# Indexer keys as a split tile of their own, and values multiplied between the weighted inputs' chunks, in an 8-core encoder layer

**Profiler page.** How to read it: one execution, slowest core, us unless ns; L and a number is a source line. 1 busy time by engine, 2 the same in 40 slices (tenths; PEclk the granted TensorE clock), 3 DMA queues, 4 the chain that set the end, 5 groups by cost and what they waited for, 6 DMA issues and landing times.

```text
span 570.5 us, 7176 instructions; the slowest of 8 cores (562.4 to 570.5 us)
## 1 busy us (share of the span) xinstructions
PE 343.3 (60%) x2644; PEld 199.8 (35%) x2644; DVE 172.8 (30%) x296; ACT 85.1 (15%) x182; POOL 200.0 (35%) x145
## 2 busy tenths in 40 slices
PE   1799998999999998856756000000000466666587
PEld 1767867566889875632112000000000000000022
DVE  0900611130322842101000774777777100000011
ACT  2623234223323312100010000000000100000001
POOL 0884656405224630000000063679766423230000
PEclk9899998999999999988665555555555655555569
DMA  8999999969979989996999999999999999999993
GB/s 221 345 342 342 338 340 325 326 212 314 342 265 324 342 324 334 334 349 214 331 342 348 343 346 330 326 337 348 342 339 341 327 341 339 346 331 346 330 336 119
DMA packets 27204, 182.85 MB, mean 321 GB/s; under 512 B 3297, under 2 KB 3713, under 8 KB 6177
## 3 DMA queue, kind: packets, MB, share of 16 engines
q1 hardware_dynamic: 17666, 114.97, 59.6%
q0 software_dynamic: 9216, 67.11, 34.8%
q10 hardware_dynamic: 288, 0.31, 0.2%
HBM read 182.12 MB, written 0.26 MB: 320 GB/s over the span
## 4 chain that ended last, share of the span: by engine, by line
DMA 51%; PE 32%; DVE 7%; issue 5%; POOL 2%; ACT 2%; SPq 1%; DVEq 0%; ACTq 0%; POOLq 0%
DMA later<-in_u,expert_index 15%; DMA later<-in_v,expert_index 15%; DMA ring<-in_w_k 13%; DMA ring<-in_w_query 7%; PE bank L866 5%; PE bank L976 5%; PE bank L919 3%; PE bank L900 3%; PE bank L915 3%; PE bank L916 3%; PE bank L998 3%; DVE later L828 2%; PE bank L896 2%; POOL w_lo L376 1%; PE bank L1141 1%
## 5 line engine op out<-in xcount | busy, mean ns | idle before, releaser
L1141 PE MATMUL bank<-later,work 128*32 128x512 f32 x160 | 37.2, 1029 | 156.3 <-DVE work L833 131.9
L376 POOL TENSOR_TENSOR w_lo<-ring,w_hi 128x512 fp32r<-128x512 f32 x64 | 86.1, 1367 | 84.1 <-ACT w_hi L410 82.9
L866 PE MATMUL bank<-ring,own_t 128*32 128x512 f32 x448 | 65.4, 710 | 15.7 <-DMA ring<-in_w_query 13.3
L1141 PEld LDWEIGHTS bank<-later,work 128*32 128x32 f32 x160 | 4.8, 139 | 188.0 <-issue 188.0
L915 PE MATMUL bank<-x_hi,w_hi 128*128 128x256 f32 x256 | 67.1, 294 | 4.7 <-ACT w_hi L410 4.7
L916 PE MATMUL bank<-x_lo,w_hi 128*128 128x256 f32 x256 | 65.3, 287 | 0.0
L354 POOL DMA_INDIRECT later<-in_u,expert_index x20 | 36.2, 1809 | 82.0 <-DVE expert_index L817 59.9
L915 PEld LDWEIGHTS bank<-x_hi,w_hi 128*128 128x128 f32 x256 | 50.2, 196 | 7.2 <-issue 7.1
L828 DVE SCALAR_TENSOR_TENSOR later<-later,work 128x2048 f32<-128x2048 f32 x20 | 45.9, 2297 | 19.6 <-DMA later<-in_u,expert_index 19.2
L916 PEld LDWEIGHTS bank<-x_lo,w_hi 128*128 128x128 f32 x256 | 50.2, 196 | 0.1
L359 POOL TENSOR_TENSOR small<-small,const 128x8 f32<-128x8 f32 (+3 forms) x9 | 9.9, 1105 | 113.0 <-DVE small L570 99.3
(11 more groups left out here) (203 smaller groups left out, 344.5 us busy)
## 6 DMA issues: line engine op xcount, KB each, us to landing
ring<-in_w_k SPq DMA_DIRECT2D x16, 1024.0 KB, 16.4
ring<-in_w_q SPq DMA_DIRECT2D x16, 1024.0 KB, 21.9
ring<-in_w_query SPq DMA_DIRECT2D x16, 1024.0 KB, 18.6
ring<-in_w_out SPq DMA_DIRECT2D x15, 1024.0 KB, 18.0
ring<-in_w_v SPq DMA_DIRECT2D x10, 1024.0 KB, 14.8
ring<-in_w_gate SPq DMA_DIRECT2D x9, 1024.0 KB, 25.5
ring<-in_w_idx SPq DMA_DIRECT2D x16, 552.0 KB, 9.8
later<-in_w_v SPq DMA_DIRECT2D x5, 1024.0 KB, 13.0
```

Of the source, the lines that this page charges most:

```text
L376: nc.gpsimd.tensor_tensor(WL[:, u, :], w, WH[:, u, :].bitcast(F32), ALU.subtract).then_inc(lo_ready, 1)
L866: ins = mm(blocks(bank, b), lhsT, w[:, BW * b:BW * (b + 1)], start=first, stop=last)
L1141: ins = mm(blocks(PEERBANK, b), DG[:, g, :], PICKED[pick_slot(n)][:, BW * b:BW * (b + 1)], start=g == 0, stop=g == PICKS - 1)
```

**Timings so far.**

- median of 3 timed runs: 574.6 us (572.15 to 596.77)
- the profiled execution: 572.1 us, span of its slowest core 570.5 us
- spans of the cores: 562.4 to 570.5 us, clock 0.752 to 0.761
- PE, PEld, DVE, ACT, POOL busy: 60%, 35%, 30%, 15%, 35%
- DMA: 182.85 MB, mean 321 GB/s
- one part of a key head (12 one-pass products, 128x256) in the chain: 1.44 us

**Computes.**

```python
hn = rms_norm(h, norm_mix[i])                       # 256 tokens x 2048
proj = hn @ w_in[i]
qa, ka, va, qb, kb, vb, qi, ki, wi = jnp.split(proj, offs, axis=-1)
# mixer A: heads 0 to 7, chunked attention with relative bias
# mixer B: heads 8 to 15, keys chosen by the indexer:
qi = partial_rope(qi.reshape(B, S, 16, 64), positions)
ki = partial_rope(ki[:, :, None, :], positions)[:, :, 0, :]     # one 64-wide key per token
logits = einsum('bqhi,bsi->bqhs', qib, k_idx) * 64 ** -0.5
score = einsum('bqh,bqhs->bqs', wb * 16 ** -0.5, relu(logits))  # top 64 keys of each query
h = h + concat([out_a, out_b]) @ w_out[i]
h = h + peer_ffn(rms_norm(h, norm_ffn[i]), ...)     # 8 heads x 16 rows of u and v per token
h = h + sigmoid(rms_norm(h, norm_ple[i]) @ ple_gate[i]) * (p[i] @ ple_proj[i])
```

**Change tried.** The 64 key columns leave the indexer tiles and become one tile `ki`, loaded behind the indexer's last tile and split like a key head, with a fourth product (low x low); its result lies on 64 partitions, so the fold goes. Head 10's split follows that of `ki`. The value tiles 8 to 15 are ordered 8, 12, 9, 13, ..., and three of the four pairs are multiplied inside `weighted_inputs(1)`, behind double chunks 3, 5 and 7; the tiles kept beside the ring are others.

```diff
 IH, IDIM = 16, 64
 IBW = IH * IDIM // B4
 IB = IBW + IH // B4
-IW = B4 * IB + IDIM
+IW = B4 * IB
 CH = 64
 TOPK = 64
 PN, PK = 128, 16
...
     if h in (10, 11):
         TILES.append(("k", h + 1))
     TILES += [("idx", k) for k in IDX_AFTER.get(h, ())]
+    if h == 9:
+        TILES.append(("ki", 0))
     TILES += [("v", t) for t in VA_AFTER.get(h, ())]
     TILES += [("out", k) for k in OUTA_AFTER.get(h, ())]
-TILES += [("v", t) for t in range(8, 16)]
+TILES += [("v", t + j) for j in range(4) for t in (8, 12)]
 TILES += [("out", k) for k in range(8, KC)]
 TILES += [("query", k) for k in range(KC)]
 TILES += [("gate", k) for k in range(KC)]
...
 POS = {tile: n for n, tile in enumerate(TILES)}
 LATE = [("gate", k) for k in range(RING + 2, KC)] + [("proj", 0), ("proj", 1)]
-BESIDE = [("v", 9)] + [("v", t) for t in range(11, 16)] + [("out", 8), ("gate", RING), ("gate", RING + 1)] + LATE
+BESIDE = [("v", t) for t in (12, 13, 10, 14, 11, 15)] + [("out", 8), ("gate", RING), ("gate", RING + 1)] + LATE
 IN_RING = [tile for tile in TILES if tile not in BESIDE]
 RING_POS = {tile: n for n, tile in enumerate(IN_RING)}
 CONST_COLS = {}
 _at = 0
-for _name, _w in (("ident", P), ("sum4", P), ("fold", Q), ("perm", P), ("iperm", IDIM), ("ifold", IDIM), ("freq", 1), ("ifreq", 1),
+for _name, _w in (("ident", P), ("sum4", P), ("fold", Q), ("perm", P), ("iperm", IDIM), ("freq", 1), ("ifreq", 1),
                   ("rank", PK), ("ones", 1), ("mhalf", 1)):
     CONST_COLS[_name] = slice(_at, _at + _w)
     _at += _w
...
             late = {("k", 5): (("pos", POSI[0:ROT, :]),),
                     ("k", 6): (("adm", ADM[0:Q, :]), ("bias", BIAS[:, :, :])),
                     ("k", 13): (("subk", SUBK[:, :, :]), ("ple", PLET[:, :, :]))}
-            width = {"idx": IW}
+            width = {"idx": IW, "ki": KC * IDIM}
             for kind, k in TILES:
                 if (kind, k) == ("out", 9):
                     sp.wait_ge(s_mm, 2)
                     load("gainf", GAINF, d["gainf"])
                 for name, dst in late.get((kind, k), ()):
                     load(name, dst, d[name])
-                if (kind, k) == ("v", 9):
+                if (kind, k) == ("v", 12):
                     sp.wait_ge(score_mm, 1)
-                if (kind, k) == ("v", 11):
-                    sp.wait_ge(part_used, PARTS * NH)
+                if (kind, k) == ("v", 13):
+                    sp.wait_ge(part_used, PARTS * len(SPLIT))
                 if (kind, k) == LATE[0]:
                     sp.wait_ge(v_used, LATE_FROM)
...
                 if n >= RING:
                     before = IN_RING[n - RING]
-                    if before[0] == "k":
-                        sp.wait_ge(lo_ready, PARTS * (before[1] + 1))
+                    if before[0] in ("k", "ki"):
+                        turn = TURN[INDEX_KEYS if before[0] == "ki" else before[1]]
+                        sp.wait_ge(lo_ready, PARTS * (turn + 1))
                     else:
                         sp.wait_ge(tile_used, used(before))
                 sp.dma_start(ring[:, n % RING, 0:width.get(kind, D)], d["w_" + kind][k]).then_inc(tile_loaded[n % RING], 16)
...
             def key_norms(grp):
                 inv_sqrt(KSCALE[:, grp, :], KSCALE[:, grp, :], (vark_ready, grp + 1), rk_ready)
-            for h in range(NH):
+            for h in SPLIT:
                 if h == 9:
                     key_norms(1)
                 for u in range(PARTS):
-                    pool.wait_ge(hi_ready, PARTS * h + u + 1)
-                    w = ring[:, RING_POS["k", h] % RING, PW * u:PW * (u + 1)]
-                    nc.gpsimd.tensor_tensor(WL[:, u, :], w, WH[:, u, :].bitcast(F32), ALU.subtract).then_inc(lo_ready, 1)
+                    pool.wait_ge(hi_ready, PARTS * TURN[h] + u + 1)
+                    n = split_width(h)
+                    w = ring[:, RING_POS[split_tile(h)] % RING, n * u:n * (u + 1)]
+                    nc.gpsimd.tensor_tensor(WL[:, u, 0:n], w, WH[:, u, 0:n].bitcast(F32), ALU.subtract).then_inc(lo_ready, 1)
                 if h == 0:
                     inv_sqrt(RSTDX, VARX, (varx_ready, 1), rstdx_ready)
                 if h == 8:
...
             def high_parts(h):
-                n = RING_POS["k", h]
+                n, wide = RING_POS[split_tile(h)], split_width(h)
                 act.wait_ge(tile_loaded[n % RING], 16 * (n // RING + 1))
                 for u in range(PARTS):
-                    if h:
-                        act.wait_ge(part_used, PARTS * (h - 1) + u + 1)
-                    nc.scalar.activation(WH[:, u, :], ring[:, n % RING, PW * u:PW * (u + 1)], ACT.Copy).then_inc(hi_ready, 1)
+                    if TURN[h]:
+                        act.wait_ge(part_used, PARTS * (TURN[h] - 1) + u + 1)
+                    nc.scalar.activation(WH[:, u, 0:wide], ring[:, n % RING, wide * u:wide * (u + 1)], ACT.Copy).then_inc(hi_ready, 1)
             act.wait_ge(loaded["xq"], 16)
...
                 act.wait_ge(tile_used, used(("idx", KC - 1)))
                 act.wait_ge(s_mm, 1)
                 nc.scalar.activation(QISB, ps[3][:, 0:IBW], ACT.Copy).then_inc(idx_evac, 1)
-                nc.scalar.activation(KISB, ps[4][:, 0:T], ACT.Copy).then_inc(idx_evac, 1)
+                act.wait_ge(part_used, PARTS * (TURN[INDEX_KEYS] + 1))
+                nc.scalar.activation(KISB[0:IDIM, :], ps[4][0:IDIM, 0:T], ACT.Copy).then_inc(idx_evac, 1)
                 nc.scalar.activation(WI, ps[3][:, IBW:IB], ACT.Copy,
                                      scale=float(IDIM) ** -0.5 * float(IH) ** -0.5).then_inc(idx_evac, 1)
             def key_squares(h):
-                act.wait_ge(part_used, PARTS * (h + 1))
+                act.wait_ge(part_used, PARTS * (TURN[h] + 1))
                 if h == 0:
                     act.wait_ge(varx_ready, 1)
                 if h >= 2:
...
             key_squares(9)
             softmax_exp(0)
             softmax_exp(1)
+            high_parts(INDEX_KEYS)
             high_parts(10)
             indexer_evac()
             probs_evac(0, 2)
...
                 tab = slice(TAB_IK, TAB_IK + T)
                 seq(nc.vector.tensor_tensor(ITMP[lo, 0:T], ps[4][lo, T:2 * T], SIN[lo, tab], ALU.mult))
                 dve.wait_ge(idx_evac, 2)
-                seq(nc.vector.tensor_tensor(KIT[lo, :], ps[4][lo, 0:T], COS[lo, tab], ALU.mult))
+                seq(nc.vector.tensor_tensor(KIT[lo, :], KISB[lo, :], COS[lo, tab], ALU.mult))
                 nc.vector.tensor_tensor(KIT[lo, :], KIT[lo, :], ITMP[lo, 0:T], ALU.add).then_inc(ki_roped, 1)
                 dve.wait_ge(ki_roped, 1)
...
                 w = tile("idx", k)
                 for b in range(B4):
-                    mm(blocks(3, b, IB), OWNT[:, chunk(k), :], w[:, IB * b:IB * (b + 1)], start=k == 0, stop=k == KC - 1)
-
-                r = slice(IDIM * (k % 2), IDIM * (k % 2 + 1))
-                for part in (XH, XL):
-                    ins = mm(ps[4][r, 0:T], w[:, B4 * IB:IW], part[:, k, :].bitcast(F32), start=k < 2 and part is XH,
-                             stop=k >= KC - 2 and part is XL)
+                    ins = mm(blocks(3, b, IB), OWNT[:, chunk(k), :], w[:, IB * b:IB * (b + 1)], start=k == 0, stop=k == KC - 1)
                 ins.then_inc(tile_used, 1)
+
+            def indexer_keys():
+
+                dst, first = ps[4][0:IDIM, 0:T], PARTS * TURN[INDEX_KEYS]
+                for u in range(PARTS):
+                    chunks = [(4 * u + i, slice(IDIM * i, IDIM * (i + 1))) for i in range(4)]
+                    pe.wait_ge(hi_ready, first + u + 1)
+                    for k, c in chunks:
+                        mm(dst, WH[:, u, c], XH[:, k, :], start=k == 0, stop=False)
+                        mm(dst, WH[:, u, c], XL[:, k, :], start=False, stop=False)
+                    pe.wait_ge(lo_ready, first + u + 1)
+                    for k, c in chunks:
+                        mm(dst, WL[:, u, c], XL[:, k, :], start=False, stop=False)
+                        ins = mm(dst, WL[:, u, c], XH[:, k, :], start=False, stop=k == KC - 1)
+                    ins.then_inc(part_used, 1)
             def key_head(h):
                 if h >= 2:
...
                         for kt in range(TT):
                             pe.wait_ge(xl_ready[kt], u + 1)
                     chunks = [(4 * u + i, slice(P * i, P * (i + 1))) for i in range(4)]
-                    pe.wait_ge(hi_ready, PARTS * h + u + 1)
+                    pe.wait_ge(hi_ready, PARTS * TURN[h] + u + 1)
                     for k, c in chunks:
                         mm(dst, WH[:, u, c], XH[:, k, :], start=k == 0, stop=False)
                         mm(dst, WH[:, u, c], XL[:, k, :], start=False, stop=False)
-                    pe.wait_ge(lo_ready, PARTS * h + u + 1)
+                    pe.wait_ge(lo_ready, PARTS * TURN[h] + u + 1)
                     for k, c in chunks:
                         ins = mm(dst, WL[:, u, c], XH[:, k, :], start=False, stop=k == KC - 1)
```

(33 more changed lines are left out.)

**Outcome.** Faster: a run takes 0.87% less time than it did.

The changed kernel takes 567.85 us (median of 9 runs, 566.49 to 570.38), the kernel before 573.85 us in the same comparison. The ratio is 0.9913, 95% interval [0.9894, 0.9932]: 5.0 us less (0.0087 x 573.85), where 11.2 us were forecast. Two of the nine runs of the kernel before (595.17 and 596.77 us) were in a slower state of the chip and do not count in the ratio, which is why it gives 5.0 us and not the 6.0 us between the medians. The spans of the eight cores lie between 558.5 and 566.2 us (before: 562.4 and 570.5 us); their average fell from 567.4 to 562.5 us.

A forecast was written before the change was run, and what follows sets the result against it. The prediction took DMA transfers to bound the kernel, with only empty queue time to win: 4.8 + 1.9 + 4.5 = 11.2 us off 574.6, given as 563.0 us, range 558 to 568.

The forecast's parts named there:

- What bounds the kernel: Whole span: DMA engines carry it, 182.85 MB at some 340 GB/s; TensorE savings count only where queues run dry.
- The gap at 120 us closes: Indexer slots come free by about 106 us instead of 112.5, head 9 ends some 6 us sooner; 4.8 us won.
- TensorE some 6 us ahead at each stage: From the indexer until the second weighted inputs: 16.1 us of key products become 7.7 us, giving that lead.
- 1.9 us won at 160 us: Release comes 6 us sooner but queues drain about 5 us sooner, so 1.9 of 2.9 us is won.
- The two stops in the last values vanish: Last value block: stops of 3.40 and 4.21 us go, as six of eight tiles run between weighted-input chunks.
- the gap at 255 to 265 us closes: TensorE reaches the output tiles about 14 us sooner, so this dry stretch closes; 4.5 us won.

**Why the prediction was half right.**

The kernel went from 573.85 to 567.85 us. The ratio, 0.9913, puts the gain at 5.0 us where 11.2 us were forecast. The main cause of the gain is that the DMA queues stand empty for less: from 110 to 280 us the empty time is 15.5 us before and 11.2 us after (mean of the eight cores, sums over windows of 1 us), 4.3 us less, against 4.9 us less in the mean span. The shortfall against the forecast 11.2 us of empty time has four parts: 2.4 us at 160 us, 2.1 us at 255 us, 1.5 us at 120 us, and 0.9 us that came new at 175 to 230 us. The largest is the step that failed. TensorE did not get 6 us ahead, since it then stood for weight tiles that had not landed, and the empty stretch around 160 us grew instead of shrinking. With 48 of the 64 new index-key products left out, so that TensorE came sooner, that stretch fell from 5.0 to 1.4 us, and the kernel from 0.9951 to 0.9915 of the time before.

- **What bounds the kernel: right.** The prediction said that only empty queues can be won, the rest being transfers at a constant rate. Eight kernels in two further comparisons bear it out, with swaps of up to 0.15% between neighbours: from 13.6 us empty (the kernel before, 1.0024) to 6.7 us (0.9915) the ratio falls with the empty time. From 280 to 520 us the rate was 339.4 GB/s before and 337.7 GB/s after the change.
- **The gap at 120 us closes, 4.8 us: mostly right.** The empty time from 110 to 135 us fell from 4.8 to 1.5 us, of which some 0.8 us is the floor of the reading (an estimate: half of the 1.7 us read in a full stretch of 50 us). It comes from the split keys: with the value pairs alone it is 4.7 and 4.3 us, with the split keys alone 1.9 us.
- **TensorE some 6 us ahead at each stage, 1.9 us won at 160 us: wrong, and the step that failed.** The prediction priced TensorE's work alone: it took 16.1 us off the indexer tiles, let 64 new products of 0.12 us follow at once, and put the waits for tiles at nothing. Once ahead, TensorE caught up with the loads. It stood for head 9's tile, for the last indexer tiles and for the key tile, 1.6, 1.6 and 1.7 us on average over the cores (2.0, 2.1 and 2.3 us on core 3), where it had waited for no tile before, on any core. The key tile gets its ring slot only when indexer tile 7 is used (118.3 us on core 3) and lands 7.5 us later. Behind the waits the granted clock was 0.50 and the first products took 0.21 us: on core 3 head 9 took 7.7 us instead of 5.8, and the 64 products 10.1 us instead of 7.7. So TensorE came to the first weighted inputs only 3.2 us sooner on average (145.7 to 142.5 us), 1.2 us on core 3, the slowest, and 1.2 us on average when both kernels were traced again (147.2 to 146.0 us). The queues, with the earlier gap closed, ran dry sooner than that, and the empty time from 135 to 175 us went from 4.0 to 4.5 us (again: 3.3 to 5.0 us). What this lead is worth was tested: without the 48 products TensorE came 5.7 us sooner (146.0 to 140.3 us), and the time fell by 2.1 us by the ratios, 3.2 us by the medians; the intervals ([0.9929, 0.9973] and [0.9886, 0.9944]) overlap a little. That kernel leaves out work and keeps the waits, so it shows the worth of the lead; how much of it the waits alone take was not measured.
- **Loading the key tile earlier brought nothing that can be measured.** With it ahead of the last ten indexer tiles the ratio was 0.9966 [0.9947, 0.9985], against 0.9951 [0.9929, 0.9973] for the change as it is, on another chip. The empty time at 160 us was down to the floor (1.7 us), that at 120 us came back (3.2 us), since the loads now waited for the split of that tile, and TensorE stood for head 10's tile instead.
- **The two stops in the last values vanish, 7.6 us of TensorE: right.** After the change the 256 matmuls take 7.4 us without a stop on core 3, and the output tiles begin 10.9 us sooner (254.3 to 243.5 us, mean), where 14 us were forecast.
- **So the gap at 255 to 265 us closes, 4.5 us: right in kind, too large.** The empty time from 230 to 280 us fell from 4.1 to 1.7 us, which is the floor of the reading: 2.4 us. The 4.5 us were those of core 3, one of the worst; cores 1 and 4 had 2.2 and 1.9 us there before, nothing to win. And the interleaving was more than was needed: with the pairs in the new order but behind the weighted inputs, a stop of 1.1 to 3.7 us was back, yet that gap stayed closed and the ratio was 0.9955, within the noise the same as the whole change on the other chip (0.9951).
- **A term not forecast.** The empty time from 175 to 230 us rose from 2.6 to 3.5 us in the first comparison; traced again it was 2.4 us with and without the change. The cause stays open.

How the gain splits between the two halves is not settled: alone they gave 0.24% and 0.16% (value pairs, two chips) and 0.12% (split keys), with intervals of some 0.2 to 0.3% either way, and an unchanged copy of the kernel before strayed by 0.24%. The whole gave 0.87% in the first comparison and 0.49% in the second, with intervals ([0.9894, 0.9932] and [0.9929, 0.9973]) that just touch.

**What to carry to other kernels.**

Where the transfers set the time, price a faster TensorE by the empty stretches of the queues, and follow each one on: in this kernel closing a gap made the queues drain sooner, so the next release had to come sooner by as much, or the gap only moved. Ask of each tile ahead whether it will have landed by the time at which the faster engine reaches it, a new tile above all; put the wait, and the lower clock behind it, in the sum. Read the gaps on all cores and not on the slowest alone, since a gap of 4.5 us on one can be none on its neighbour.

**What was not expected of the hardware.**

- Runs of short matmuls stop where no wait is shown. Before the change 113 and then 126 matmuls with a weight load each ran at 29 ns apiece, with stops of 3.40 and 4.21 us behind them. The instruction queue moved one 16 KB packet in 240 to 242 us and one in 248 to 250 us, and TensorE went on at 244.3 and 252.2 us, a few us behind each. After the change, with double chunks of weighted inputs (3.7 us each) between bursts of 64, 64 and 128 matmuls, there was no such stop on seven cores and one of 0.91 us on the eighth. The Trainium skill ("Runtime: NRT & Kernel Launch", Instruction fetch mechanics) states that instructions come in 16 KiB blocks of 256 and that this is mostly hidden. The size of the blocks agrees: 126 matmuls and as many loads are 252 instructions, and the page of the profile has 22 packets with 0.36 MB on that queue. If the stops are this fetch, it was not hidden in this stretch; that they are is read from the times alone, and no run tested it.
- Waits for a tile cost more than their own length. On core 3 TensorE was busy 2.1 us from 120 to 126 us, with two waits of 2.1 and 2.3 us; work went on at 126.5 us, and until 132.3 us each product took 0.21 us, at a granted clock of 0.50.
- The same kernel differs from one comparison to the next: the kernel before took 573.85 us in the first (whose chip is not on record) and 578.33 and 577.1 us later on two different chips, and the same change gave 0.9913 in the first and 0.9951 in the last. From 280 to 520 us the kernel before moved 339.4 GB/s in the first trace and 336.5 GB/s in the last.
